# One VectorE subtract for both halves of the heads in the recurrence's triangular inverse

### What is the reference?

```python
def step(S, inp):
    r_t, d_t, kk_t, a_t, k_t, v_t = inp
    sa = jnp.einsum('bhvk,bhk->bhv', S, -kk_t)
    S = S * d_t[:, :, None, :] + sa[..., None] * (kk_t * a_t)[:, :, None, :] + v_t[..., None] * k_t[:, :, None, :]
    return S, jnp.einsum('bhvk,bhk->bhv', S, r_t)
```

### Which lines change?

For every level but the last, the two subtracts of 128x256 become one of 128x512, which waits for both halves' products and raises the semaphore by 2. The two halves of its PSUM operand lie in banks 1 and 3; to have them in the order of the halves, half 0's products move from bank 3 to bank 1 and half 1's from bank 1 to bank 3, and the `x` products of the halves change places between banks 4 and 2. The last level keeps two operations, which now both wait for the second half. TensorE's waits are as before.

```diff
-        inv_step = [psum[:, 512 * b + 384:512 * b + 640] for b in (3, 1)]
+        inv_step = [psum[:, 512 * b + 384:512 * b + 640] for b in (1, 3)]
+        inv_both = shaped(psum[:, 512:512 * 5], 2, 1024)
         inv_u, inv_t = [v[:, 0:P] for v in inv_step], [v[:, P:2 * P] for v in inv_step]
-        inv_x = [banks[b][:, 256:384] for b in (4, 2)]
+        inv_x = [banks[b][:, 256:384] for b in (2, 4)]
...
-            def l_dve(c, i, half):
+            def l_dve(c, i):
                 if i >= nlev(c):
                     return
-                tu = tu_r[c % 2][:, half]
-                dve.wait_ge(sem("rw_tx"), 2 * (lev0(c) + i) + half + 1)
+                tu = tu_r[c % 2]
+                dve.wait_ge(sem("rw_tx"), 2 * (lev0(c) + i) + 2)
                 if i < nlev(c) - 1:
-                    flat = tu.rearrange("p a b c -> p (a b c)")
-                    tt(flat, flat, inv_step[half], ALU.subtract).then_inc(sem("rw_t"), 1)
+                    flat = tu.rearrange("p h a b c -> p h (a b c)")
+                    tt(flat, flat, inv_both[:, :, 384:640], ALU.subtract).then_inc(sem("rw_t"), 2)
                 else:
-                    flat = tu[:, 0].rearrange("p b c -> p (b c)")
-                    tt(flat, flat, inv_u[half], ALU.subtract).then_inc(sem("rw_t"), 1)
+                    for half in range(2):
+                        flat = tu[:, half, 0].rearrange("p b c -> p (b c)")
+                        tt(flat, flat, inv_u[half], ALU.subtract).then_inc(sem("rw_t"), 1)
...
                 if chain:
-                    l_dve(n - 1, 0, 0)
-                    l_dve(n - 1, 0, 1)
+                    l_dve(n - 1, 0)
```

More of the change, by code:

```diff
@@ L2970, in _ @@
                 if chain:
-                    l_dve(n - 1, 1, 0)
-                    l_dve(n - 1, 1, 1)
+                    l_dve(n - 1, 1)
                 if new:
@@ L2981, in _ @@
                 if chain:
-                    l_dve(n - 1, 2, 0)
-                    l_dve(n - 1, 2, 1)
+                    l_dve(n - 1, 2)
                 if older:
@@ L2989, in _ @@
                 if chain:
-                    l_dve(n - 1, 3, 0)
-                    l_dve(n - 1, 3, 1)
+                    l_dve(n - 1, 3)
                 if outer:
@@ L2999, in _ @@
                 if chain:
-                    l_dve(n - 1, 4, 0)
-                    l_dve(n - 1, 4, 1)
+                    l_dve(n - 1, 4)
             def split_heads(k, a, x):
```

### What did one profiled run look like?

One profiled execution on the slowest core, in us unless ns is written; L12 is line 12 of the kernel. 1 busy time (PEld: TensorE's weight loads), 2 busy tenths in 40 slices (PEclk: granted clock), 3 DMA queues, 4 the chain that ended last, 5 costly groups with the idle time before them and its releaser, 6 DMA issues.

```text
span 2051.4 us, 37023 instructions
## 1 busy us (share of the span) xinstructions
PE 1965.1 (96%) x14460; PEld 1213.9 (59%) x14460; DVE 1223.8 (60%) x2455; ACT 658.1 (32%) x1520; POOL 704.4 (34%) x832
## 2 busy tenths in 40 slices
PE   8999999899998988999988999999999999999999
PEld 6445566677776874455444445565656574747473
DVE  5375564377775557776566438756565565656473
ACT  5004553355554226666644222101010111101020
POOL 3000000266564002122102005556565656555561
PEclk9999999999998989999999999999999999999999
DMA  7000112201016811000055601111111111111112
GB/s 230 1 0 21 31 31 70 100 4 25 4 31 143 214 31 44 6 7 11 1 157 174 210 0 42 42 41 41 42 41 41 42 41 42 41 41 42 41 42 87
DMA packets 96651, 115.73 MB, mean 56 GB/s; under 512 B 32251, under 2 KB 68028, under 8 KB 96414
## 3 DMA queue, kind: packets, MB, share of 16 engines
q1 hardware_dynamic: 90718, 101.82, 16.1%
q10 hardware_dynamic: 3840, 6.29, 1.2%
q0 software_dynamic: 1920, 5.25, 0.8%
HBM read 104.75 MB, written 12.64 MB: 57 GB/s over the span
## 4 chain that ended last, share of the span: by engine, by line
PE 85%; DVE 10%; ACT 3%; issue 2%; POOL 0%; DMA 0%; DVEq 0%; POOLq 0%; ACTq 0%
PE psum L1706 41%; PE psum L1709 35%; PE psum L2336 2%; PE psum L2218 2%; PE psum L2393 1%; DVE arena L3091 1%; DVE arena L3263 1%; DVE arena L3234 1%; DVE arena L3117 1%; ACT arena L1561 1%; DVE arena L2902 1%; DVE arena L3223 1%; PE psum L1938 1%; DVE arena L2873 1%; DVE arena L3236 0%
## 5 line engine op out<-in xcount | busy, mean ns | idle before, releaser
L1706 PE MATMUL psum<-arena 64*64 64x64 f32 (+18 forms) x8892 | 971.8, 317 | 38.9 <-ACT arena L1561 8.3
L1709 PE MATMUL psum<-arena 128*128 128x272 f32 (+3 forms) x3776 | 806.6, 385 | 6.7 <-DVE arena L3263 5.5
L1706 PEld LDWEIGHTS psum<-arena 64*64 64x64 f32 (+7 forms) x8892 | 531.5, 149 | 387.5 <-issue 221.3
L1709 PEld LDWEIGHTS psum<-arena 128*128 128x128 f32 (+2 forms) x3776 | 505.3, 173 | 303.2 <-issue 217.0
L3285 DVE TENSOR_TENSOR arena<-arena,psum 128x512 f32<-128x512 f32 x224 | 153.9, 687 | 216.8 <-PE psum L1709 215.8
L3263 DVE TENSOR_TENSOR arena<-arena,psum 128x272 f32<-128x272 f32 x328 | 141.6, 434 | 100.1 <-PE psum L1709 98.3
L1668 ACT ACTIVATE arena<-psum 128x272 f32<-128x272 f32 x64 | 25.4, 397 | 545.0 <-PE psum L1709 544.9
L1053 POOL MEMSET arena<- 64x512 f32 x3 | 1.6, 519 | 356.5 <-DVE arena L2864 356.4
L1137 POOL TENSOR_TENSOR arena<-arena 128x544 f32<-128x544 f32 x49 | 65.8, 1343 | 165.1 <-PE psum L1709 165.1
L1561 ACT ACTIVATE arena<-psum,arena 128x640 f32<-128x640 f32 (+7 forms) x128 | 89.0, 699 | 49.7 <-DVE arena L3091 49.5
L1103 POOL TENSOR_TENSOR arena<-arena 128x504 f32<-128x504 f32 x8 | 8.2, 1026 | 256.5 <-DVE arena L3105 256.5
(11 more groups left out here) (341 smaller groups left out, 2112.8 us busy)
## 6 DMA issues: line engine op xcount, KB each, us to landing
arena<-in_w_up_dram SPq DMA_DIRECT2D x7, 2048.0 KB, 8.8
arena<-in_w_down_dram SPq DMA_DIRECT2D x7, 2048.0 KB, 7.8
arena<-in_cache_slc_kv_dram SPq DMA_DIRECT2D x96, 128.0 KB, 2.6
arena<-in_cache_cmp_kv_dram SPq DMA_DIRECT2D x72, 128.0 KB, 4.1
arena<-in_x_prompt_dram SPq DMA_DIRECT2D x16, 512.0 KB, 13.5
arena<-in_w_in_dram SPq DMA_DIRECT2D x13, 512.0 KB, 3.9
arena<-in_cache_cmp_kv_dram ACTq DMA_DIRECT2D x48, 128.0 KB, 4.1
arena<-in_w_in_dram SPq DMA_DIRECT2D x2, 2048.0 KB, 19.6
```

Of the source, the lines that this page charges most:

```text
L1706: return nc.tensor.matmul(out, lhsT, rhs, start=start, stop=stop)
L1709: return nc.tensor.matmul(out, lhsT, rhs, start=start, stop=stop, skip_group_check=True)
```

### How long did it take before?

| | before |
|---|---|
| median of 3 runs | 2052.15 us (2049.02 to 2052.91) |
| the profiled execution's own time | 2053.13 us |
| its span | 2051.4 us |
| TensorE (PE) busy | 1965.1 us, 96% |
| VectorE (DVE) busy | 1223.8 us, 60% |
| 392 to 592 us, of the recurrence: PE / DVE busy | 190.83 us / 143.87 us of 200 |

### What was expected?

TensorE's fixed order was taken to set the pace in the recurrence. 16 periods x 0.3 us made about 5 us slower, less 1 us given back by VectorE's saved time: 2052 + 4 = 2056 us, between 2050 and 2060 us.

### Faster or slower?

New time over old: 1.0071, so slower.

| | before | after |
|---|---|---|
| median | 2051.35 us (2049.02 to 2052.91) | 2067.35 us (2062.56 to 2069.12) |
| ratio, 95% interval | | 1.0071 (1.0055 to 1.0087) |
| profiled execution: own time / span | 2053.13 / 2051.4 us | 2067.64 / 2066.0 us |
| PE busy / DVE busy | 1965.1 / 1223.8 us | 1964.2 / 1213.2 us |
| first to last transposes of the keys (one a chunk, 17 chunks) | 387.45 to 599.42: 211.97 us | 387.44 to 610.91: 223.47 us |

The kernel is 16 us slower; the prediction was 2056 us with a range to 2060. VectorE has 10.6 us less to do, and TensorE's work is the same. Of the 14.6 us between the two spans, 11.5 us lie inside the recurrence and 3.1 us behind it.

A forecast was written before the change was run, and what follows sets the result against it.

The forecast's parts named there:

- TensorE's order as the bound: In the recurrence, TensorE runs one fixed order of small products and waits for VectorE where its filler between levels is short.
- The saving: VectorE's work on the subtracts: about 0.15 us less per level, 9 us over 65 levels, giving back 1 us of time.
- the length of the joined operation: Joined subtract over 128x512: 682 ns, as the score mask of that shape takes, against 416 ns for each half.
- the second level: Level 1 in the program: joined subtract ends 0.2 us later, delaying the score mask TensorE waits for; 0.2 us a period lost.
- level three: Level 2 in the program: loses nothing, since both halves are ready long before VectorE is free.
- levels one and four together: Levels 0 and 3 in the program: 0.1 us a period allowed, since more filler stands between the subtract and its reader.
- The sum: Whole recurrence: 16 periods x 0.3 us, about 5 us slower, less 1 us given back by VectorE's saved time.

### Why was the prediction wrong: the release of the first half was not priced?

**What happened.** Joining the two subtracts makes TensorE wait at four levels where it had hardly waited. With the banks changed and the halves still subtracted one by one the kernel took 2054.04 us against 2051.87 us (ratio interval 0.9996 to 1.0019), so the join is the cause. It costs a period of the recurrence that is free of other stalls 1.05 us, 12.99 to 14.04 us, in two ways. The subtract starts later, after the second half's products: with two subtracts that both wait for them the period was 13.40 us, which is 0.41 us of the loss. And the joining itself costs the other 0.64 us: the first half's result, which TensorE needs first, is released only with the second's, 0.69 us after the start and not 0.42 us, and the one operation starts 0.07 us later behind the same products than the pair (0.09 and 0.02 us behind their end). No run separates these last two.

**Right: slower, and TensorE's order as the bound.** The prediction said that TensorE sets the pace, that shorter subtracts save nothing by themselves, and that the join delays what TensorE waits for. VectorE's busy time fell by 10.6 us and the kernel became 16 us slower. The saving was overrated on the way: it was put at 0.15 us a level, 9 us in all, and 1 us was taken off the time for it. Two subtracts in a row overlap in the trace and take 0.75 us together, so the join saved 0.06 us a level, 49.0 less 44.7 us, and the losses of the single levels leave nothing that it gave back.

**Right: the length of the joined operation.** It was put at 682 ns by the score mask of the same shape; it takes 687 ns. The Trainium skill, page "VectorE: DVE Perf Modes", section "The TRN2 errata", gives (N + 151) / 0.96 ns for a float32 add of two tensors. By it an estimate is 424 ns for 256 columns and 691 ns for 512. This case's subtracts, with one operand in PSUM, agree within 2%, with 416 and 687 ns.

**Right in size: the second level (level 1 in the program).** It was to lose 0.2 us a period, since half 1's products end later. With the join at that level alone the period grew by 0.24 us and the time by 0.30% (0.18% to 0.41%). The chain was another than said: TensorE waited for the joined subtract itself, at the next level's product, and not for the score mask behind it.

**Wrong: "level three loses nothing, because there both halves are ready long before VectorE is free" (level 2 in the program).** The second half is ready only about when VectorE is: two subtracts that both wait for it start 0.06 us later than before against TensorE's transposes. That alone costs nothing, as this step of the period stayed at 2.92 us. But what TensorE waits for is the end of the operation that holds half 0. Before, that end came 0.27 us after the start of four transposes that take 0.66 us, and was hidden under them. The joined operation starts 0.13 us later than the pair did and lasts 0.69 us, so its end comes at 0.68 us, and TensorE starts 0.14 us behind it. With the join at this level alone the step from those transposes on grew by 0.24 us, and the time by 0.17% (0.03% to 0.30%).

**Wrong: 0.1 us a period for levels one and four together (0 and 3 in the program), "since more filler stands between".** Joined alone, the first level cost 0.39 us in its step of the period and 0.24% in time, the fourth 0.17 us in its step and 0.19% in time: 0.56 us together. The filler was never measured. At the first level TensorE's filler ended at 462.47 us, 0.18 us before the end of the subtract that had begun at 461.96 us; at the fourth it waited about 0.4 us, of which 0.2 us would have been spent waiting for ScalarE anyway.

**The sum.** The prediction had 0.3 us a period, the measured one is 0.39 + 0.24 + 0.24 + 0.17 = 1.04 us. The step that failed is the same in the three levels that missed: they were put at 0 and at 0.1 us without pricing when the first reader is let go, which is the joined operation's end and 0.14 us more to TensorE's start, against the end of the work that TensorE has in front of it. At the first level the later start has a part in the loss too: with two subtracts that wait for the second half they start 0.22 us later there. Of the 14.6 us between the two profiled spans, 11.5 us lie in the recurrence. The other 3.1 us lie behind it, in work that the change does not touch. They were not explained, and among the profiles of the eight kernels of this study that part varies from 1451.7 to 1459.9 us.

**A rule against it.** The Trainium skill, page "VectorE: DVE Perf Modes", section "Rules for kernel authors", advises to keep the number of chained VectorE operations small. That holds for VectorE's own time, as 49.0 us of subtracts became 44.7 us here; the measured time of the kernel went the other way, by 16 us, as TensorE reads the two results one after the other.

### What carries over to other kernels?

Two operations whose results are read one after the other are a pipeline of two stages; before joining them, look up for each reader when its own part was released and whether the work in front of it lasts until the joined operation's end plus the step from engine to engine (0.14 us here). The 4.3 us that VectorE no longer spends on the subtracts brought nothing back here. A level that starts only 0.13 us later can still lose 0.24 us, and a small loss in a loop of 16 periods with four levels each is 64 small losses.

### What did the runs show of the hardware?

- The releaser that the profile names can be a bystander. In the kernel after, 14 waits were put down to GpSimd's mask, which ended 0.07 us before TensorE's start; with the join at level 0 alone, 7 of the 14 such waits between 400 and 592 us had VectorE's name and 7 GpSimd's, for the same place and the same length of 0.3 us.
- VectorE's operations on two SBUF tensors seem to stand still while GpSimd works on SBUF. One product of two SBUF tensors on VectorE (128x256, L2950) takes a median of 1450 ns in the kernel before and 1136 ns in the kernel after (L2952), where it starts later beside the same operation of GpSimd. It ends 0.28 to 0.29 us behind GpSimd's in both, at 477.62 and 483.85 us. The first pair is from the timeline of the kernel before, the second from that of the kernel after:

```profile
476.06 1.28 POOL L1057 TENSOR_TENSOR arena<-arena 128x512 f32<-128x512 f32 x1
476.16 1.46 DVE L2950 TENSOR_TENSOR arena<-arena 128x256 f32<-128x256 f32 x1
```

```profile
482.29 1.27 POOL L1058 TENSOR_TENSOR arena<-arena 128x512 f32<-128x512 f32 x1
482.71 1.14 DVE L2952 TENSOR_TENSOR arena<-arena 128x256 f32<-128x256 f32 x1
```

  The Trainium skill, page "SBUF — State Buffer", section "SBUF: two separate sides", says that the port pair which the two share is locked for a whole instruction, when VectorE's has two SBUF inputs, and that the other engine then stands still. These rows agree. Most probably this also cost TensorE time: where GpSimd's mask ended 0.3 us later, the decay of the state took 0.67 instead of 0.42 us, and the step from VectorE's first factor to the transposes of the keys was 0.18 us longer. The subtracts of this study have one operand in PSUM and kept their 416 to 418 ns in every run.
- Runs of one and the same kernel spread over some 9 us and mostly go with TensorE's mean granted clock. The kernel before took 2048.78 us at 0.986 in one run and 2056.08 us at 0.983 in another on the same chip. Single-run differences of a few microseconds are thus no evidence here; the lengths of the undisturbed periods are, as they repeat within 0.01 us or so.
